# Norm sums behind the gate's second part, odd tiles' mixing in the scores' bank, and the first group's even spread sums in idle memory

**Profile.** How to read it: one execution, slowest core, us unless ns; L and a number is a source line. 1 busy time by engine, 2 the same in 40 slices (tenths; PEclk the granted TensorE clock), 3 DMA queues, 4 the chain that set the end, 5 groups by cost and what they waited for, 6 DMA issues and landing times.

```text
span 3678.0 us, 59306 instructions; the slowest of 8 cores (3647.6 to 3678.0 us)
## 1 busy us (share of the span) xinstructions
PE 3233.2 (88%) x19124; PEld 1754.6 (48%) x19124; DVE 1977.4 (54%) x3702; ACT 1448.3 (39%) x2877; POOL 403.5 (11%) x767
## 2 busy tenths in 40 slices
PE   5689998888999999889899999988899997987797
PEld 2344445435654444435564444543566443453365
DVE  4555555645555564654555555564554645655443
ACT  4432525424344343534324353443433434363222
POOL 1011110100111111001011111010001111100000
PEclk8799999989999999999999999998999999999998
DMA  9477787775588677577558786677657876776744
GB/s 185 108 130 125 135 141 131 150 161 102 105 138 155 124 138 144 114 173 146 105 102 144 144 146 122 124 152 167 117 104 127 146 138 132 138 119 157 166 87 110
DMA packets 164535, 492.06 MB, mean 134 GB/s; under 512 B 28136, under 2 KB 34064, under 8 KB 164240
## 3 DMA queue, kind: packets, MB, share of 16 engines
q0 software_dynamic: 109312, 395.47, 62.3%
q1 hardware_dynamic: 54928, 92.82, 8.4%
HBM read 854.60 MB, written 29.04 MB: 240 GB/s over the span
## 4 chain that ended last, share of the span: by engine, by line
PE 56%; DVE 18%; issue 9%; ACT 9%; DMA 7%; DVEq 1%; ACTq 0%; SPq 0%; POOL 0%; POOLq 0%
PE bk L654 21%; PE bk L640 19%; PE bk L630 6%; DVE scr L1024 4%; DMA scr<-cumd 3%; PE bk L607 3%; DVE h L989 3%; PE bk L590 2%; PE bk L620 2%; ACT hid L954 1%; DMA oss<-hT 1%; DVE scr L1065 1%; DVE scr L1191 1%; DVE scr L1188 1%; DMA hT<-ssm 1%
## 5 line engine op out<-in xcount | busy, mean ns | idle before, releaser
L640 PE MATMUL bk<-h,ring 128*128 128x512 bf16 (+1 forms) x5120 | 1033.2, 359 | 89.3 <-ACT hid L954 39.1
L654 PE MATMUL bk<-hid,ring 128*128 128x512 bf16 (+1 forms) x5120 | 1024.2, 358 | 90.2 <-ACT hid L954 46.6
L654 PEld LDWEIGHTS bk<-hid,ring 128*128 128x128 bf16 x5120 | 503.5, 100 | 556.0 <-issue 163.9
L640 PEld LDWEIGHTS bk<-h,ring 128*128 128x128 bf16 x5120 | 501.8, 100 | 552.1 <-issue 161.2
L1219 POOL DMA_DIRECT2D ring<-wall x752 | 397.5, 534 | 3221.9 <-PE bk L640 1200.1
L954 ACT ACTIVATE hid<-bk 128x512 bf16<-128x512 f32 (+1 forms) x640 | 333.2, 530 | 653.3 <-PE bk L640 652.4
L1088 DVE TENSOR_TENSOR hid<-hid 128x512 bf16<-128x512 bf16 (+1 forms) x576 | 217.9, 380 | 671.2 <-ACT hid L954 669.2
L1098 DVE TENSOR_TENSOR xT<-xT,bk 128x512 f32<-128x512 f32 (+1 forms) x640 | 380.3, 604 | 366.9 <-PE bk L654 363.5
L607 PE MATMUL bk<-hT,ring 128*128 128x512 bf16 (+1 forms) x2560 | 503.1, 353 | 28.8 <-ACT mixT L868 11.8
L1024 DVE SCALAR_TENSOR_TENSOR scr<-scr,cvt 128x512 f32<-128x512 f32 x384 | 286.9, 750 | 190.7 <-ACT scr L838 162.8
L607 PEld LDWEIGHTS bk<-hT,ring 128*128 128x128 bf16 x2560 | 250.9, 99 | 249.2 <-issue 40.9
(11 more groups left out here) (145 smaller groups left out, 2684.2 us busy)
## 6 DMA issues: line engine op xcount, KB each, us to landing
ring<-wall POOLq DMA_DIRECT2D x752, 512.0 KB, 9.6
scr<-cumd SPq DMA_DIRECT2D x68, 512.0 KB, 7.4
hT<-ssm SPq DMA_DIRECT2D x64, 256.0 KB, 5.0
oss<-hT SPq DMA_DIRECT2D x64, 256.0 KB, 4.5
xT<-xp SPq DMA_DIRECT2D x4, 2048.0 KB, 18.9
yp<-xT SPq DMA_DIRECT2D x3, 2048.0 KB, 9.0
yp<-xT SPq DMA_DIRECT2D x2, 640.0 KB, 3.2
rowsT<-rows SPq DMA_DIRECT2D x4, 268.0 KB, 8.1
```

Source lines behind the costliest of these rows:

```text
L640: ins = h.matmul(bk[bank[i]][:, 0:n], lhsT=sub(ring[:], sl * 2048 + (f % 2) * 1024 + k * 128, [[1, 128]]), rhs=h2[:, k, c0:c0 + n], start= ...
L654: ins = h.matmul(bk[bank[i]][:, 0:n], lhsT=sub(ring[:], sl * 2048 + (f % 2) * 1024 + o * 128, [[1, 128]]), rhs=hid[:, HSLOT[G, u, f], 0:n] ...
```

**Timings so far.**

| what | value |
|---|---|
| time, median of 3 runs | 3822.02 us (3668.53 to 4000.12) |
| the profiled execution's own time | 3679.57 us |
| its span, slowest core (cores 3647.6 to 3678.0) | 3678.0 us |
| PE busy | 3233.2 us, 88% |
| DVE, ACT, POOL busy | 54%, 39%, 11% |
| granted TensorE clock, mean by core | 0.945 to 0.954 |
| chain that ended last, by engine | PE 56%, DVE 18%, issue 9%, ACT 9%, DMA 7% |

**Reference program.**

```python
h = rmsnorm(x, g1)
proj = h @ w_in                     # u, v, bgate, cgate, hb, z, xbc, dt
ya = chunk_mlp(gelu(u), gelu(v), w_s, b_s)      # A: u * (tril(W_s) v + b), chunks of 128
yb = bgate * causal_dwconv(cgate * hb)          # B
xs, Bm, Cm = split(silu(causal_dwconv(xbc)))    # C: SSD with state
a = dt * A
cum = cumsum(a)                                 # within a chunk of 128
decay = exp(where(tril, cum_t - cum_s, -inf))
y = ssd(xs, dt, A, Bm, Cm, h0) + d_skip * xs
yc = rmsnorm(y * silu(z), ssm_norm)
x = x + concat([ya, yb, yc]) @ w_out
x = x + square(relu(rmsnorm(x, g2) @ w_ff1)) @ w_ff2
```

**Change tried.** The norm sum is placed only after a slot that holds a `gate2` step, where it was a slot with a `gate` step. Odd tiles' `A` goes to bank 4. The opening's norm of group 1 is spread among the mixers' slots, where it stood behind them. For group 0, even tiles' spread sums go to the memory of `hid` (the feed-forward's hidden rows, not yet in use); tile 0's load is placed at the first z projection, tile 1's in the first mixer slot, and tile t+2's in tile t.

```diff
--- before.py
+++ after.py
@@ -128,7 +128,7 @@
         ([("prep2", (H // 4,))] if H % 4 == 0 else []) + [("dtc", (H,))] + part("cp", 0), [("xs", (H, 0))] + xu(2),
         part("gp", 0), part("hp", 0) + [("yb", (H, 0))], [("xs", (H, 1))] + xu(3),
         part("cp", 1) + part("gp", 1), part("hp", 1) + [("yb", (H, 1)), ("cum", (H,))], [("xs", (H, 2))] + xu(4),
-        [("zp", (H, 0))], [("xs", (H, 3))] + xu(5),
+        [("zp", (H, 0))] + ([] if H else [("cumld", (0, 0))]), [("xs", (H, 3))] + xu(5),
         [("zp", (H, 1))], [("xs", (H, 4))] + xu(6),
         [("zp", (H, 2))], [("xs", (H, 5))] + xu(7),
         [("xs", (H, 6))] + [("zp", (H, t)) for t in range(3, nt)], [("xs", (H, 7))],
@@ -141,12 +141,13 @@
 def s_slots(G):
 
     g = G % 4
-    yield 0.6, [("cumld", (G, 0)), ("ecum", (G,)), ("A", (G, 0))]
+    yield 0.6, ([("cumld", (G, 0))] if G else []) + [("ecum", (G,)), ("A", (G, 0))] + ([] if G else [("cumld", (G, 1))])
     yield 0.6, [("A", (G, 1))] + ([("sload", (G,))] if g == 3 else [])
+    ahead = 1 if G else 2
     pend = [[], [], [], []]
     for t in tiles(g):
         yield 1.0, pend[0] + [("dd", (G, t)), ("T", (G, t)), ("BC", (G, t))]
-        yield 1.0, pend[1] + [("xev", (G, t))] + ([("cumld", (G, t + 1))] if t + 1 < NT[g] else [])
+        yield 1.0, pend[1] + [("xev", (G, t))] + ([("cumld", (G, t + ahead))] if t + ahead < NT[g] else [])
         yield 1.0, pend[2] + [("xd2", (G, t))]
         if t >= 2:
             yield 0.6, [("A", (G, t))]
@@ -183,7 +184,7 @@
     for i, sl in enumerate(slots):
         out.append(sl)
         while k < len(norm) and (k + 1) * len(slots) <= (i + 1) * len(norm):
-            if norm[k] and norm[k][0][0] == "n1ss" and not any(q[0] == "gate" for q in sl[1]):
+            if norm[k] and norm[k][0][0] == "n1ss" and not any(q[0] == "gate2" for q in sl[1]):
                 break
             out.append((0.3, norm[k]))
             k += 1
@@ -219,7 +220,7 @@
     norm = list(norm_steps("n1", G + 2)) if G + 2 < NG else []
     main = list(s_slots(G + 1)) if G + 1 < NG else []
     last = [(0.3, q) for q in norm_steps("fn", G - 1)] if G >= 13 else []
-    if G < 0 or (G + 1) % 4 == 3:
+    if (G + 1) % 4 == 3:
         slots = last + main + [(0.3, q) for q in norm]
     else:
         slots = last + spread(main, norm)
@@ -294,7 +295,7 @@
     return {
         "n1ss": [(5, ("n1ln",))], "n2ss": [(6, ("n2ln",))], "fnss": [(5, ("fnln",))],
         "cum": [(7, ("ecum", "cums")), (6, ("cumt",))],
-        "A": [(3, ("Amix",))], "T": [(3, ("xsD",))], "BC": [(4, ("Bt", "cbm"))],
+        "A": [(4 if kind == "A" and key[1] % 2 else 3, ("Amix",))], "T": [(3, ("xsD",))], "BC": [(4, ("Bt", "cbm"))],
         "Y": [(5, ("y2",)), (6, ("y1",)), (7, ("S",))], "YDs": [(5, ("y2",)), (6, ("y1",))],
         "sb": [(3 if kind == "sb" and key[1] % 2 else 7, ("bS",))], "YT": [(4, ("yt",))],
     }.get(kind, [])
@@ -478,6 +479,12 @@
 
         cur[0] = 0
         cumB = carve([1024])
+        hid_f = hid.bitcast(F32)
+        cumH = bass.AP(hid_f, 0, [[NHID * 256, 128], [1, 1024]])
+
+        def cumb(G, t):
+
+            return cumH if G == 0 and t % 2 == 0 else cumB
         hT_f = hT.bitcast(F32)
         Sin = [bass.AP(hT_f, 512 * i, [[2560, 128], [1, 512]]) for i in range(NSIN)]
         decT2 = [carve([1024], BF16) for _ in range(2)]
@@ -680,11 +687,11 @@
                     pe.wait_ge("wmm", G // 4 + 1)
                     pe.wait_ge("brow", 16 * (G // 4 + 1))
                     for j in range(2):
-                        h.matmul(bk[3][:, j * 128:(j + 1) * 128], lhsT=sel_b[:],
+                        h.matmul(bk[bank[i]][:, j * 128:(j + 1) * 128], lhsT=sel_b[:],
                                  rhs=brow_b[:, v * 256 + j * 128: v * 256 + (j + 1) * 128], start=True, stop=False)
                         for hh in range(2):
                             q = 2 * j + hh
-                            ins = h.matmul(bk[3][64 * hh:64 * hh + 64, j * 128:(j + 1) * 128],
+                            ins = h.matmul(bk[bank[i]][64 * hh:64 * hh + 64, j * 128:(j + 1) * 128],
                                            lhsT=vb[:, t, q * 64:(q + 1) * 64], rhs=wmT[:, v, q, :],
                                            start=False, stop=True, tile_position=(0, 64 * hh))
                     ins.then_inc(sems["A"], 1)
@@ -905,10 +912,13 @@
                 elif kind == "dd":
                     G, t = key
                     ac.wait_ge("dd", m)
-                    h.activation(cumB, cumB, AF.Relu).then_inc(sems["rl"], 1)
+                    cb_ = cumb(G, t)
+                    h.activation(cb_, cb_, AF.Relu).then_inc(sems["rl"], 1)
                     ac.wait_ge("rl", m)
                     ac.wait_ge("YD", m - 2)
-                    h.activation(decT2[t % 2], cumB, AF.Exp, scale=-1.0).then_inc(sems["dec"], 1)
+                    if G == 0:
+                        projections_done(ac, 0)
+                    h.activation(decT2[t % 2], cb_, AF.Exp, scale=-1.0).then_inc(sems["dec"], 1)
                 elif kind == "xev":
                     G, t = key
                     ac.wait_ge("BC", V["BC", key])
@@ -1110,13 +1120,13 @@
                     dv.wait_ge("A", m)
                     dv.wait_ge("ug", V["up_", (G, 1, NSUB(G) - 1)])
                     cs = slice(t * 128, (t + 1) * 128)
-                    h.tensor_tensor(mixT[:, 0:2, cs], bk[3][:, 0:256].rearrange("p (j t) -> p j t", j=2), mixT[:, 0:2, cs],
+                    h.tensor_tensor(mixT[:, 0:2, cs], bk[bank[i]][:, 0:256].rearrange("p (j t) -> p j t", j=2), mixT[:, 0:2, cs],
                                     ALU.mult).then_inc(sems["Amix"], 1)
                 elif kind == "dd":
                     G, t = key
                     dv.wait_ge("cumi", 16 * m)
                     dv.wait_ge("cums", V["cum", (G,)])
-                    c3 = cumB.rearrange("p (h t) -> p h t", h=8)
+                    c3 = cumb(G, t).rearrange("p (h t) -> p h t", h=8)
                     h.tensor_tensor(c3, sub(cums[:, t * 8:t * 8 + 1], 0, [[1, 8], [0, 128]]), c3, ALU.subtract).then_inc(sems["dd"], 1)
                 elif kind == "xev":
                     G, t = key
@@ -1276,12 +1286,13 @@
                 elif kind == "cumld":
                     G, t = key
                     sp.wait_ge("cumo", 16 * CUMO[G])
-                    if t == 0:
+                    if t == (1 if G == 0 else 0):
                         projections_done(sp, G)
-                    sp.wait_ge("dec", far["dd"])
+                    if G or t > 1:
+                        sp.wait_ge("dec", V["dd", (G, t - 2)] if G == 0 else far["dd"])
                     sp.wait_ge("cumi", 16 * (m - 1))
                     src = cumd[G % 2, t * 8:t * 8 + 8, :].rearrange("(a h) t -> a (h t)", a=1)
-                    h.dma_start(out=cumB, in_=src.partition_broadcast(128)).then_inc(sems["cumi"], 16)
+                    h.dma_start(out=cumb(G, t), in_=src.partition_broadcast(128)).then_inc(sems["cumi"], 16)
                 elif kind == "Su" and key[0] % 4 == 3 and key[1] == 3:
                     l = key[0] // 4
                     sp.wait_ge("S", m)
```

**After the run.** Slower: a run takes 0.93% more time than it did.

| | before | after |
|---|---|---|
| time, median of 7 runs | 3766.69 us (3668.53 to 4000.12) | 3715.40 us (3705.68 to 3998.69) |
| profiled execution's own time | 3679.57 us | 3705.68 us |
| its span, slowest core | 3678.0 us | 3704.1 us |
| PE busy | 3233.2 us, 88% | 3213.0 us, 87% |
| granted TensorE clock, mean by core | 0.945 to 0.954 | 0.945 to 0.952 |

The ratio of the times is 1.0093, with a 95% interval of 1.0056 to 1.0129: the kernel became about 34 us slower. The medians point the other way because more runs of before than of after fell among those with a die at a lower clock; the ratio leaves those out. The forecast was 3635 us, 1% faster. The trace of after has 18863 matmul records for 19124 weight loads, that of before 19124 for 19124, so the two PE busy times cannot be compared closely.

The account below looks back on a forecast made before the run. TensorE, 88% busy, sets the pace outside the opening; spread-sum loads and the tile chain set it inside. Gains of 16 + 14 + 12 = 42 us, less some clock loss, from 3668.5 and 3679.6 gave about 3635 us; range up to 3820.

Parts of the forecast that it names:

- the credit: Norm sums, moved from slot 15 to 11 in groups with ten norm steps: wait on L1191 nearly goes, 14 us credited.
- The odd tiles' part: Mixing: the second multiply's wait for the first one's product goes for odd tiles, T waits a little; 12 us credited.
- the opening to win 16 us: Opening: load 1 starts some 15 us sooner, 12 credited; norm of group 1 leaves the tail, 4 credited.
- The step from tile to tile: Opening: later tiles follow each other by 10.9 us, claimed more than a load takes, so most of 15 us stays.
- The forecast's way to be slower: Feed-forward: norm work placed elsewhere delays ScalarE's relu; 46.6 us at L654 doubling would give 3682 us; chance of slower 0.05.
- its wide part: Whole kernel: the range reaches up to 3820 us because executions of the same kernel spread from 3668.5 to 4000.1 us.

**Why the prediction was wrong.**

The main cause of the measured outcome is the moved norm sum. With only its rule changed the kernel took 1.0084 times as long (31 us of the 34 that the whole change lost); with only the mixing's bank changed 1.0057 (21 us); with only the opening changed 0.9959 (15 us won). With all changes but the sum's rule it took 1.0016.

- The norm sum was to lose its wait of 21.8 us for the gate's add, and 14 us were credited for it. The wait went, to 0.7 us, and the credit is the step that failed, with its sign. The wait stood in or just ahead of a hole that TensorE has in any case, because ScalarE reaches the feed-forward's relu only behind the gate's square, logarithm and exponential and the next tile's relu and exponential. In the feed-forward of a layer's last group TensorE had had 3.42 us of the feed-forward's second products (L654), whose relus were done, and the sum's 1.89 us in that time, and then waited 0.23 us for the relu of its first products (L640). Moving the sum four slots earlier took both away, because the list of steps is spread by weights and the slot with the gate slid behind those second products; TensorE now waited 4.88 us. With only the sum's rule changed, TensorE got past that relu 4.0 us later and took 1.8 us longer for the products behind it, with the clock at a lower level (0.51 in place of 1.00 in the six microseconds around the hole's end, in the kernel after): nearly all of the 5.5 to 6.6 us by which these three stages grew. The forecast looked at the sum's wait alone and not at what the move did to the gate's place. Idle products put into the hole took back the clock's share, 2.0 to 2.2 us in each of the three, and nothing of the 4.0. In the groups with two sums the old place was not free, which the same run shows: three of those four became 2.5 to 6.8 us longer.
- The odd tiles' part of the 28.3 us of the second mixing multiply's wait was to go, for 12 us. It went, all of it, and the kernel with this part alone is 21 us slower. The wait stood a few products ahead of a longer one, for the first spread sums of the group, and more came back there than had gone: 43.4 us at the relu for 29.5 at the multiply, mean of the cores. In one feed-forward 3.21 us at the multiply became one wait of 4.95 us for the relu. TensorE was also at its lower clock longer, 7 us worth of time in all. Where the next group is a layer's fourth, the first spread sums landed 3.0 us later, which was not traced to its cause; with the sum's rule alone they landed 1.7 us later there too. Twelve idle products in each such hole, 31 us of work in all, brought the kernel from 1.0057 to 1.0008 of the time of before, and the time at the lower clock accounts for all of that. The missing step was to ask of each removed wait which wait comes next, and what the clock does after it.
- The second spread load was to start at about 76 and the opening to win 16 us. This part alone won 15 us, with an interval of 10 to 20, but the traces show 8.1 us of it at the first output projection, and 10.1 with the whole change, so the nearness of the number is in part luck. The way was another: load 0 was held by the store of the sums (6.09 us) and landed at 84.3, and load 1, which waits for load 0's landing, was issued at 84.36. What followed was nevertheless sooner, since load 1 no longer waited for tile 0's exponential (91.62 before) and the norm left the tail. The step from tile to tile, 10.9 us, was also called longer than a load, and of the two loads of before one took 10.45 us and the other 11.89.
- The forecast's way to be slower was that norm work placed elsewhere delays the relu on ScalarE, whose 46.6 us at the second product might double, at 3682 us. That wait rose to 64.8 us; with the first product's the relu waits did double, from 85.7 to 170.8. That was the right place, with the wrong cause and too small a price: ScalarE had no more to do (1448.3 us busy before, 1448.0 after), but its work for the gate now fell on a time when TensorE had only first products to do, which fill their three banks and then need the relu.
- The measured 3715.4 us lay within the range, but its wide part was there for the spread of the executions, and the way of the change was forecast wrong.

The Trainium skill, in "TensorE: Matmul & The Clock Gate", section "HAM oscillation — how this bites in real kernels", tells of a product loop in which each wait for data throttles TensorE again, so that the next tile starts cold. The traces here agree, with a wait for ScalarE in place of one for data: 4.88 us of standing and a clock of 0.51 behind it. The Trainium skill says in the same page's section "Part 1: The HAM clock gate (the "warmup" mystery)" that the gate's trace events of three measured kernels were at half or full rate only; the clock records of all eight traces here hold 0.5 and 1.0 and nothing between.

**What to carry to other kernels.**

A wait in a list of waits is a gain only if nothing waits right behind it: before removing one, follow the engine to its next stop and see whether both end with the same release. Work that stands in a hole of the bounding engine is free and may keep its clock up, so it should be moved only into another hole. Where a list is spread by weights, a step that is moved takes its neighbours with it: compare the whole order of the two lists around each stop, not the one step. Of a change with three parts, time each alone: here the part that won 15 us was hidden beneath two that lost 31 and 21.

**What the runs showed of the hardware.**

Adding 31 us of products that nobody reads to TensorE, the bounding engine, made a kernel 18 us faster (1.0057 to 1.0008 of the time before), with 35 us less at the lower clock level. The clock fell behind a stop of 3.2 us as well as behind one of 4.9: 16 products of 512 columns took 5.31 and 5.79 us behind them, and 3.62 us where the stop was filled.
